# Turning the trunk during routing, adding the last bias on VectorE, and splitting the width bodies into three narrow and eight wide

### What does this kernel compute?

```python
def _moe(h, router, w_gate, w_up, w_down):
    b, t, d = h.shape
    xt = h.reshape(b * t, d)
    logits = (xt @ router).astype(jnp.float32)
    top_v, top_i = lax.top_k(logits, TOP_K)          # 2 of 8
    probs = jax.nn.softmax(top_v, axis=-1)
    combine = jnp.einsum('nk,nke->ne', probs,
                         jax.nn.one_hot(top_i, N_EXPERTS, dtype=jnp.float32)).astype(h.dtype)
    out = jnp.zeros_like(xt)
    for e in range(N_EXPERTS):
        out = out + combine[:, e:e + 1] * _swiglu(xt, w_gate[e], w_up[e], w_down[e])
    return out.reshape(b, t, d)

def _layer(x, mod, p, ffn, s0_gla, s0_gdn, latent):
    ...
    f = ffn(x * (1 + sc2) + sh2)
    x = _layer_norm(ALPHA * x + g2 * f, p['ln2_g'], p['ln2_b'])
    return x, st_gla, st_gdn
```

### What does the change do?

Trunk turning moves into `route`'s block, behind the rank matmuls, with all copies on ScalarE; two tiles go through `y_rows` first since `x_tok` lies over `x`. The last bias of tiles 0 to 3 is added by VectorE, no longer by GpSimd. The branch tree tests first for the three narrowest widths; these are tested one by one, and the eight wide ones by halves.

```diff
--- before.py
+++ after.py
@@ -1945,6 +1945,9 @@
             share = wide[:, 0, 160:160 + 2 * TT].rearrange("p (i t) -> p i t", i=2)
             return row_of, slot_row, share
 
+        def token_trunk():
+            return x[:].rearrange("p k t -> p (k t)").rearrange("p (t f) -> p t f", t=TT)
+
         def route(l):
 
 
@@ -1984,6 +1987,10 @@
             inner = sem("route_inner", l)
             chosen_ready = sem("route_chosen", l)
             sent = sem("route_rows_sent", l)
+            x_turned, x_kept = sem("moe_trunk_turned", l), sem("route_trunk_kept", l)
+            x_tok = token_trunk()
+
+            X_ORDER = ((TT - 1, 1), (TT - 2, 2), (0, 3), (1, 1), (2, 2))
             row_of, slot_row, _ = token_tables()
             with nc.Block() as block:
                 @block.gpsimd
@@ -2028,6 +2035,14 @@
                                      start=True, stop=True)
                     nc.tensor.matmul(psum[:, 0, 512 + P:512 + P + 2], until[:, 0, :], ones.to_broadcast([P, 2]),
                                      start=True, stop=True).then_inc(ranks.sem, ranks.up())
+
+                    pe.wait_ge(turned_read.sem, turned_read.at(TT))
+                    for n, (t, pair) in enumerate(X_ORDER):
+                        if n >= 3:
+                            pe.wait_ge(x_kept.sem, x_kept.at(n - 2))
+                        for k in range(KD):
+                            ins = nc.tensor.transpose(psum[:, pair, k * P:(k + 1) * P], x[:, k, t * P:(t + 1) * P], ident[:])
+                        ins.then_inc(x_turned.sem, x_turned.up())
 
                 @block.vector
                 def _(dve):
@@ -2095,6 +2110,17 @@
                             .then_inc(turned_read.sem, turned_read.up())
                     act.wait_ge(lead.sem, lead.at(1))
                     nc.scalar.activation(share[:, 1, :], share[:, 1, :], ACT.Exp).then_inc(lead_exp.sem, lead_exp.up())
+
+                    for n, (t, pair) in enumerate(X_ORDER[:2]):
+                        act.wait_ge(x_turned.sem, x_turned.at(n + 1))
+                        nc.scalar.activation(y_rows[:, t, :], psum[:, pair, :], ACT.Copy, scale=ALPHA)\
+                            .then_inc(x_kept.sem, x_kept.up())
+                    act.wait_ge(x_turned.sem, x_turned.at(TT))
+                    for t, pair in X_ORDER[2:]:
+                        nc.scalar.activation(x_tok[:, t, :], psum[:, pair, :], ACT.Copy, scale=ALPHA)
+                    act.wait_ge(x_kept.sem, x_kept.at(2))
+                    for t, pair in X_ORDER[:2]:
+                        nc.scalar.activation(x_tok[:, t, :], y_rows[:, t, :], ACT.Copy)
 
         def feed_forward(l):
 
@@ -2295,10 +2321,9 @@
             rows_in = [sem(f"moe_rows_in_by_{e}", l) for e in ("scalar", "vector")]
             rows_out = sem("moe_rows_out", l)
             choices_in = [sem(f"moe_choices_in_{t}", l) for t in range(TT)]
-            x_turned, x_kept = sem("moe_trunk_turned", l), [sem(f"moe_trunk_kept_by_{e}", l) for e in ("scalar", "vector")]
             rows_spread = sem("moe_rows_spread", l)
             end_scalar, end_vector = sem("end_scalar", l), sem("end_vector", l)
-            biased, stored = sem("end_biased", l), sem("end_stored", l)
+            stored = sem("end_stored", l)
 
             GROUPS = ((0, 3), (3, TT))
             SCALAR_ORDER = [("spread", 0), ("spread", 2), ("weigh", 0), ("weigh", 1), ("sum", 0), ("square", 0), ("weigh", 2),
@@ -2307,8 +2332,9 @@
                             ("root", 1), ("norm", 3), ("norm", 4)]
             VECTOR_ORDER = [("spread", 1), ("spread", 3), *((n, t) for t in range(3) for n in ("mix", "gate", "residual", "shift")),
                             ("scale", 0), ("offset", 0), *((n, 3) for n in ("mix", "gate", "residual")), ("gain", 0),
-                            ("shift", 3), *((n, 4) for n in ("mix", "gate", "residual")), ("gain", 1), ("shift", 4),
-                            ("gain", 2), ("scale", 1), ("offset", 1), ("gain", 3), ("gain", 4), ("bias", 4)]
+                            ("shift", 3), ("bias", 0), *((n, 4) for n in ("mix", "gate", "residual")), ("gain", 1),
+                            ("shift", 4), ("bias", 1), ("gain", 2), ("scale", 1), ("offset", 1), ("bias", 2),
+                            ("gain", 3), ("bias", 3), ("gain", 4), ("bias", 4)]
 
             def by_scalar(step, t):
                 return end_scalar.at(SCALAR_ORDER.index((step, t)) + 1)
@@ -2320,8 +2346,7 @@
             first_rows, second_rows = x_slots, h_rows
             assert l == DEPTH - 1
 
-            x_tok = x[:].rearrange("p k t -> p (k t)").rearrange("p (t f) -> p t f", t=TT)
-            last_tile = y_rows[:, TT - 1, :]
+            x_tok = token_trunk()
 
             gate_rows, gain_row, bias_row = [[u[:, 2 * i:2 * i + 2, :].rearrange("p s w -> p (s w)")[:, 0:D]
                                               for i in range(4)][n] for n in (slice(0, 2), 2, 3)]
@@ -2334,7 +2359,7 @@
                       tmp[:, 2:4, :].rearrange("p a t -> p (a t)")[:, 0:D]]
 
             WIDTHS = (4, 5, 6, 7, 8, 10, 12, 14, 16, 18, 20)
-            NARROW_WIDTHS = 7
+            NARROW_WIDTHS = 3
             assert WIDTHS[0] == P // STEP and WIDTHS[-1] == T // STEP
 
             def pieces(width):
@@ -2363,10 +2388,7 @@
                         turn(e, False)
                     turn(NE - 1, True)
                     for t in range(TT):
-                        if t < TT - 1:
-                            sp.wait_ge(biased.sem, biased.at(t + 1))
-                        else:
-                            sp.wait_ge(end_vector.sem, by_vector("bias", TT - 1))
+                        sp.wait_ge(end_vector.sem, by_vector("bias", t))
                         dst = out["yp"][0] if t == 0 else out["ys"][0, (t - 1) * P:t * P, :]
                         sp.dma_start(dst, first_rows[:, t, :]).then_inc(stored.sem, stored.up(16))
                     sp.wait_ge(stored.sem, stored.at(16 * TT))
@@ -2398,11 +2420,6 @@
                             pool.indirect_dma_start(dst[:, t, :], None, sorted_out,
                                                     bass.IndirectOffsetOnAxis(ap=row_of[:, i, t:t + 1], axis=0))\
                                 .then_inc(choices_in[t].sem, choices_in[t].up(16))
-                    for t in range(TT - 1):
-                        pool.wait_ge(end_vector.sem, by_vector("gain", t))
-                        nc.gpsimd.tensor_tensor(first_rows[:, t, :], first_rows[:, t, :], bias_row, ALU.add)\
-                            .then_inc(biased.sem, biased.up())
-
                 @block.tensor
                 def _(pe):
                     def turn(e, width):
@@ -2463,32 +2480,22 @@
                                 ins = nc.tensor.transpose(psum[:, pair_of(b), m * P:(m + 1) * P],
                                                           h[:, m, b * P:(b + 1) * P], ident[:])
                             ins.then_inc(turned.sem, 1 + (fill if b == blocks[-1] else 0))
-                    for n, t in enumerate((TT - 1, *range(TT - 1))):
-                        if n == 4:
-                            pe.wait_ge(x_kept[0].sem, x_kept[0].at(1))
-                        for k in range(KD):
-                            ins = nc.tensor.transpose(psum[:, n % 4, k * P:(k + 1) * P], x[:, k, t * P:(t + 1) * P], ident[:])
-                        ins.then_inc(x_turned.sem, x_turned.up())
-                    for q in range(2):
-                        pe.wait_ge(x_kept[q].sem, x_kept[q].at(3 - q))
-
                     with pe.Fori(0, NE) as e:
                         used = pe.value_load(steps_used[0:1, bass.ds(e, 1)], min_val=P // STEP, max_val=T // STEP)
 
-                        def narrow_first(widths):
-
-                            turn_or_wider(widths, 1 if widths[0] < NARROW_WIDTHS else len(widths) // 2)
-
-                        def turn_or_wider(widths, cut):
+                        def turn_or_wider(widths):
 
                             if len(widths) == 1:
                                 turn(e, widths[0] * STEP)
                                 return
+                            cut = 1 if len(widths) == NARROW_WIDTHS else len(widths) // 2
+                            if len(widths) == len(WIDTHS):
+                                cut = NARROW_WIDTHS
                             with pe.If(used < widths[cut - 1] + 1):
-                                narrow_first(widths[:cut])
+                                turn_or_wider(widths[:cut])
                             with pe.Else():
-                                narrow_first(widths[cut:])
-                        narrow_first(WIDTHS)
+                                turn_or_wider(widths[cut:])
+                        turn_or_wider(WIDTHS)
 
                     for q in range(2):
                         pe.wait_ge(rows_in[q].sem, rows_in[q].at(TT * NE))
@@ -2500,14 +2507,6 @@
 
                 @block.scalar
                 def _(act):
```

(31 more changed lines are left out.)

### What does the profiler show before the change?

The page is one execution under the profiler, slowest core; times in us unless marked ns, Lnnn a source line. Parts: engine busy times, 40 slices in busy tenths (PEclk is TensorE's granted clock), DMA queues, the critical chain, the costliest instruction groups (busy, mean ns, idle before and its releaser), DMA issues. The chain is left out here.

```text
span 2907.6 us, 48276 instructions
## 1 busy us (share of the span) xinstructions
PE 2472.5 (85%) x20678; PEld 2027.4 (70%) x20679; DVE 958.7 (33%) x1681; ACT 719.1 (25%) x1152; POOL 297.3 (10%) x458
## 2 busy tenths in 40 slices
PE   5999678997699999979995798857794999889981
PEld 4555468887599999945554787846793444889981
DVE  1623243543522222227323565421111000222125
ACT  1141241223422122131513323231111000222124
POOL 3300011110300000100000121111001000111003
PEclk8999888997899999989998898868897999999996
DMA  8122035581123123201220000215572232999872
GB/s 212 51 58 58 19 96 142 138 214 37 51 75 99 53 74 95 64 15 51 58 61 9 6 3 2 59 42 153 151 227 61 80 89 64 258 260 257 237 210 112
DMA packets 535314, 290.91 MB, mean 100 GB/s; under 512 B 22226, under 2 KB 528436, under 8 KB 535091
## 3 DMA queue, kind: packets, MB, share of 16 engines
q1 hardware_dynamic: 519280, 265.32, 33.8%
q0 software_dynamic: 15520, 22.11, 2.3%
q10 hardware_dynamic: 291, 0.10, 0.0%
HBM read 289.56 MB, written 29.36 MB: 110 GB/s over the span
## 5 line engine op out<-in xcount | busy, mean ns | idle before, releaser
L2436 PE MATMUL psum<-h_after,ring 128*128 128x128 f32 (+3 forms) x2816 | 481.8, 335 | 7.0 <-DVE h_after L2595 7.0
L2436 PEld LDWEIGHTS psum<-h_after,ring 128*128 128x128 f32 x2816 | 395.9, 195 | 93.4 <-issue 83.7
L688 PE MATMUL psum<-h_after,ring 128*128 128x512 f32 (+1 forms) x832 | 229.3, 438 | 15.4 <-PEq L515 15.4
L2452 PE MATMUL psum<-u_closing,ring 128*128 128x128 f32 (+3 forms) x1408 | 236.6, 330 | 0.0
L688 PE MATMUL psum<-h_first,ring 128*128 128x512 f32 (+1 forms) x832 | 228.1, 437 | 5.0 <-PEq L515 5.0
L2452 PEld LDWEIGHTS psum<-u_closing,ring 128*128 128x128 f32 x1408 | 193.6, 191 | 42.1 <-issue 41.9
L688 PEld LDWEIGHTS psum<-h_after,ring 128*128 128x128 f32 x832 | 127.3, 193 | 117.1 <-issue 116.6
L2601 DVE TENSOR_TENSOR u_closing<-work_closing,psum 128x640 f32<-128x640 f32 x88 | 72.3, 821 | 402.1 <-PE psum L2436 402.1
L688 PEld LDWEIGHTS psum<-h_first,ring 128*128 128x128 f32 x832 | 126.7, 192 | 106.0 <-issue 105.5
L1845 PE MATMUL psum<-ffn_trunk_high,ffn_weights_high 128*128 128x320 f32 x704 | 162.4, 312 | 17.2 <-DVE ffn_trunk_low L2220 17.1
L1845 PE MATMUL psum<-ffn_trunk_low,ffn_weights_high 128*128 128x320 f32 x704 | 161.2, 310 | 0.0
(11 more groups left out here) (568 smaller groups left out, 3792.8 us busy)
## 6 DMA issues: line engine op xcount, KB each, us to landing
ring<-in_w_ada_dram SPq DMA_DIRECT2D x96, 512.0 KB, 7.1
ring<-in_moe_w_gate_dram SPq DMA_DIRECT2D x88, 512.0 KB, 4.8
ring<-in_moe_w_up_dram SPq DMA_DIRECT2D x88, 512.0 KB, 5.0
ring<-in_moe_w_down_dram SPq DMA_DIRECT2D x64, 704.0 KB, 7.0
ring<-in_w_in_dram SPq DMA_DIRECT2D x52, 512.0 KB, 3.8
ring<-in_ffn_w_gate_dram SPq DMA_DIRECT2D x22, 512.0 KB, 3.9
ring<-in_ffn_w_up_dram SPq DMA_DIRECT2D x22, 512.0 KB, 3.8
ring<-in_ffn_w_down_dram SPq DMA_DIRECT2D x16, 704.0 KB, 4.5
```

The lines of the kernel that those rows point to most:

```text
L688: ins = nc.tensor.matmul(psum[0:m, n % 4, c0:c1], w[:, k, :], h[:, k, c0:c1], start=(k == 0), stop=(k == KD - 1))
L2436: ins = nc.tensor.matmul(psum[:, i % 4, c0:c1], w[:, k, :], h[:, k, c0:c1], start=(k == 0), stop=(k == KD - 1))
L2452: ins = nc.tensor.matmul(psum[:, m % 4, c0:c1], w[:, k, :], hidden[k][:, c0:c1], start=(k == 0), stop=(k == FT - 1))
```

### How long did it take before?

| What | Value |
|---|---|
| profiled execution / its span | 2909.43 us / 2907.6 us |
| TensorE matmul busy, weight load busy | 2472.5 us (85%), 2027.4 us (70%) |
| VectorE, ScalarE, GpSimd busy | 958.7 us, 719.1 us, 297.3 us |
| mean granted TensorE clock | 0.912 |
| GpSimd's last send in routing starts | 1964.19 us |
| first token fetch of the first expert on GpSimd, last one | 1971.11 us, 1976.37 us |
| instruction queue q8 | 189 packets, 3.10 MB |

### What was expected?

The prediction took the order of TensorE's work to bound the kernel. Savings of 9 + 20 + 4 = 33 us, against a 2 us allowance for the extra join, led to 2879 us, range 2868 to 2890.

### Did it help?

New time over old: 0.9894, so faster.

The changed kernel takes 2876.21 us (median of 3 runs, 2874.3 to 2878.6) where the kernel before takes 2909.59 us: 33.4 us less. The ratio on record, formed over the executions and not from the two medians, is 0.9894 with a 95% interval of 0.9864 to 0.9924, which stands for 31 us, between 22 and 40 us. The profiled execution took 2874.3 us, its span is 2872.5 us.

What follows compares the result with a forecast made beforehand.

Steps and rivals of the forecast that it cites:

- The trunk: Between routing's barrier and the first expert: turning the trunk moves into idle routing time, 9 us saved, less if token fetch ends last.
- The tree: Search for the third expert's 512-column body: three jumps over bodies instead of eight, each waiting for code, 20 us saved.
- two opposite readings: Five fewer jumps before the 512-column body: 24 us at 4.8 us each, or 17 us spread over the passage's ten jumps.
- The extra join: Narrow bodies leave through two joins: 2 us allowed; at worst 4.8 us at each of eight experts, 38 us, 2915 us total.
- The tail: End of kernel: VectorE loses about 8.3 us of stretching by GpSimd, gains four additions, 4.9 us partly hidden; 4 us saved.

Runs made afterwards that it cites:

- run 20: Not a label but part of "run 20 times": the kernel before, unchanged, executed 20 times beside the experiments; 2907.91 us (2893.86 to 2917.2).

### Why was the prediction right, and where its terms were off?

The main cause of the measured 33.4 us is that TensorE is held up less in two places, and that GpSimd is out of the tail. The largest part is the branch tree's. From the two traces: 14.0 us of waiting for the code of branch targets on the way to the one wide expert, 8.8 us of turning the trunk between a barrier and the first expert, 4.9 us of VectorE's time in the tail, where GpSimd's additions had stretched its operations, and 3.1 us of GpSimd's drain at the end of the program, together 30.8 us. Each showed when it was changed alone: with the new branch tree alone the stretch ahead of the wide expert fell from 37.1 to 22.9 us with the first expert and the tail where they were, and the kernel took 2887.24 us; with the trunk's move alone the first expert came 10.5 us behind the barrier in place of 19.1, and the kernel took 2900.07 us; with the bias on VectorE alone the tail fell from 44.67 to 39.78 us and its end from 6.54 to 3.41 us, and the kernel took 2898.58 us (before on that chip: 2907.91 us).

**The trunk, predicted 9 us: 8.8 us.** The prediction moved the turning of the trunk into the routing, where TensorE and ScalarE were idle, and took it to be free there. That held. The transposes and copies fitted into the time in which GpSimd sends rows to DRAM: ScalarE's last copy ended at 1950.1 us, the last send began at 1958.0 us. Its reservation, that the first fetch of tokens could end last, was close to coming true: the token rows land at 1973.89 us, the last test of the branch tree ends at 1974.09 us, and the first transpose starts at 1974.45 us. Faster branches alone would win some 0.5 us there: in a tree that halves everywhere the code was ready 3.2 us ahead of the rows, and the first transpose started 0.04 us behind their landing.

**The tree, predicted 20 us: 14.0 us.** The mechanism was right, a failing test mostly stalls some 4.7 us on the code it jumps to, but the count was wrong. The prediction had seven tests failing ahead of the half with 512 columns and one inside it, because it read the constant 7 of the old tree as a number of bodies. It is a width: only 4, 5 and 6 were tested one by one, and five tests failed in all. It also had the three failing tests of the new tree all stall. The trace shows the one at 6 done in 0.23 us; its target lies right behind the 192-column body that had just run. Five stalls became two, and 3 x 4.7 us is 14.1 us. The high median of 4.8 us that the prediction read was right; two opposite readings (17 and 24 us for five fewer) had been averaged to 20 on top of a wrong count. That nearness is the reason was tested with a tree that halves everywhere, where the first failing test on that way, the one at 8, jumps over two bodies that had not run and stalled 4.10 us. This tree took one stall off the passage between two 192-column experts (16.6 to 12.0 us) and, with one failing test fewer but as many stalls, left the passage to 512 columns where it was (19.8 us in both).

The Trainium skill, "Runtime: NRT & Kernel Launch", section "Instruction fetch mechanics", says that a taken branch to code outside the engine's current window forces a fetch before execution goes on. The trace agrees, with 3.4 to 5.5 us per such branch and packets on the instruction queue in step with them.

**The extra join, allowed for with 2 us and feared with 38 us: 0.** The prediction had it that a narrow body would leave through two joins instead of one and might wait for their code. The passage between 128-column experts kept 0.23 us of issue. Each body still leaves with one branch in the trace, and where 128 follows 128 or 160 follows 128 no packet of the instruction queue q8 moves at all. From 2515 to 2660 us, over three such passages of the kernel after, the DMA queues show no q8:

```profile
DMA packets 74494, 38.05 MB, mean 262 GB/s; under 512 B 3552, under 2 KB 74018, under 8 KB 74493
## 3 DMA queue, kind: packets, MB, share of 16 engines
q1 hardware_dynamic: 71478, 36.08, 101.5%
q0 software_dynamic: 3015, 1.96, 4.2%
q14 instruction: 1, 0.01, 0.0%
```

**The tail, predicted 4 us: 8.0 us.** The sum for VectorE held nearly: it set 8.3 us of stretching against four new additions of 1.2 us, partly hidden in waits, and took 4 us; the tail fell by 4.9 us. What it left out is the end of the program. GpSimd's drain ended 7.4 us after its last addition, 3.1 us after SyncE had the last store, and all engines wait for it in the closing barrier. With tile 3's addition alone back on GpSimd the 3.1 us were back; with tile 0's alone they were not. The chain of waits did not show this, and the waits of SyncE name TensorE's queue for it; the drain stood only in the instructions of the barrier's line.

**The sum** was 33 less 2 = 31 us, and the traces give 30.8 us: the errors of the tree (-6) and of the tail (+4) and the unneeded allowance (+2) cancelled, and that was luck. The medians differ by 33.4 us, and the profiles by 35.1 us. The 6.2 us that the two profiles differ by ahead of the barrier are not shown to belong to the change, and without them the profiles differ by 29 us. Eight profiles of kernels with the same program up to the routing were released at that barrier between 1953.5 and 1970.3 us, and the kernel before, run 20 times beside the experiments, took 2893.9 to 2917.2 us. That scatter goes with the granted TensorE clock: of those 20 executions the longest (span 2915.5 us) had a mean clock of 0.910 and the shortest (2892.0 us) 0.916, and the shortest with the trunk moved alone (2876.6 us) had 0.922. The kernel with the tree alone, which measured 21 us (15 to 28) where its one changed stretch gives 14 us, fits this: its profile was 7.6 us ahead at the barrier, in code that it shares with before, and from 300 to 700 us its mean granted clock was 0.88 against 0.85. Why the clock is granted differently from one execution to the next stays open, and no run varied it alone.

### What carries over to other kernels?

In a tree of branches over large bodies, count the jumps whose target is neither the code that just ran nor right behind it, and not the tests: a stalled jump cost about 4.7 us here and one to code at hand 0.1 to 0.2 us. A repeated width is no guarantee: between two 192-column experts the tests at 4 and 5 stalled 4.34 and 4.70 us, for the way to the body leads back over code in front of it. What follows for the layout, and was not built here, is that the body that usually runs next should lie right behind. Before a constant goes into a sum, check it against the records; six branch records stood in the trace where the prediction counted more, and that alone would have shown the error. When work leaves an engine near the end of a program, look at the instructions of the closing barrier's line, for a drain can hold the end though the engine is long done with its work.

### What did the runs show of the hardware that I had not expected?

- GpSimd's drain ends 7.4 us after its last addition over 128x1024 elements, the same in three kernels (2899.96 to 2907.39 us; 2864.72 to 2872.15; 2854.20 to 2861.62), where VectorE's drain ends with its last operation.
- A jump to code not at hand took TensorE 3.4 to 5.5 us; a jump out of and back over a whole 128-column body took 0.20 and 0.22 us when the same body had just run, though it is some 1,090 instructions long.
- The stretches that the change touches repeat to 0.01 us in the tail and to about 1.3 us around the branches (18.6 to 19.9 us of "issue" on the way to the wide expert in four kernels with the new tree), while the code ahead of them, the same in every kernel, moved by 17 us among eight profiles. Stretches settled here what the medians, with intervals of 13 us, could not.
